# Rows of experts three to eight fetched from memory by indirect transfers, in place of gathering products

### Which function is being tuned?

```python
def moe_swiglu(h, router, w_gate_up, w_down):
    logits = (hf @ router).astype(jnp.float32)
    top_v, top_i = lax.top_k(logits, TOP_K)          # 2 of 8 for each token
    gates = jax.nn.softmax(top_v, axis=-1)
    ...
    for e in range(N_EXPERTS):                       # D_FF_EXPERT = 3584
        out = out + combine[:, e:e + 1] * swiglu(hf, w_gate_up[e], w_down[e])
...
x = layer_norm(DEEPNORM_ALPHA * x + ffn + ple, ln2_g[i], ln2_b[i])
```

### What does the change do?

The normed rows are also stored to a table in memory, with 128 rows of zeros behind them, and the low part of the rows (`xbl`) waits for that store. The index of each slot's token is found an expert earlier. GpSimd fetches the rows of expert three and each later one by an indirect transfer, TensorE transposes them in two groups of four (`turn_rows`), and ScalarE copies them to `picked`. The gathering products in the loop and their picks go; that of the first two experts stays. The loop over pairs becomes one over single experts, and the last two stages stand outside it. The four residual additions move from the last ending to expert two.

```diff
-            def slot_group(y, e, p):
-
-                pe.wait_ge(x_free[(y + 1) % 2], 4 * e + 2 * p + (y + 7) // 2 + 1)
+            def slot_group(y, e, s=0):
+
+                pe.wait_ge(x_free[(y + 1) % 2], 5 * e + (9 + y + s) // 2 + 1)
                 return bank[5 + (y + 1) % 2]
-
-            def gather(p):
-
-                pe.wait_ge(pick_ready, 2 * NB * (p + 1))
-                for q in range(4):
-                    pe.wait_ge(x_free[(q + 1) % 2], 10 * p + (q - 5) // 2 + 1)
-                    gather_rows(bank[5 + (q + 1) % 2], q)
...
-            def middle(it, e, p):
-
-                h0 = it * ESTEPS
-
-                def turn_next(i, y):
-
-                    return lambda: turn_hidden(i, it, y, e, p)
-
-                gate(1, order[("g", 1)], it, h0 + 2, turn_next(0, 1))
-                down(0, order[("d", 0)], it)
-                psx = slot_group(2, e, p)
-                pe.wait_ge(pickw_ready, NB * (it + 1))
+            def turn_pick(y, n, e, s):
+
+                psx = slot_group(y, e, s)
+                pe.wait_ge(pickw_ready, NB * (n + 1))
                 for b in range(NB):
                     mm = pe.transpose(psx[:, b * P:(b + 1) * P], pickw[:, b, :], ident)
                 mm.then_inc(x_full, 1)
+
+            def turn_rows(it, e):
+
+                for j in range(2):
+                    psx = slot_group(6 + j, e)
+                    pe.wait_ge(rows_gathered, 16 * it)
+                    for n in range(4):
+                        mm = pe.transpose(psx[:, n * P:(n + 1) * P], slot_rows[:, (4 * j + n) * P:(4 * j + n + 1) * P], ident)
+                    mm.then_inc(x_full, 1)
+
+            def middle(it, e, s=0, rows=True, final=False):
+
+                h0 = it * ESTEPS
+                late = -2 if final else 0
+
+                def turn_next(i, y):
+
+                    return lambda: turn_hidden(i, it, y, e, s if y <= 5 else late)
+
+                gate(1, order[("g", 1)], it, h0 + 2, turn_next(0, 1))
+                down(0, order[("d", 0)], it)
+                turn_pick(2, it + 1, e, s)
                 up(1, order[("u", 1)], it, h0 + 2, turn_next(1, 3))
                 down(1, order[("d", 1)], it)
                 gate(2, order[("g", 2)], it, h0 + 4, turn_next(2, 4))
                 down(2, order[("d", 2)], it)
                 up(2, order[("u", 2)], it, h0 + 4, turn_next(3, 5))
                 down(3, order[("d", 3)], it)
-                gate(3, order[("g", 3)], it, h0 + 6, turn_next(4, 6))
+                if rows and not final:
+                    turn_rows(it, e)
+                gate(3, order[("g", 3)], it, h0 + 6, turn_next(4, 8))
                 down(4, order[("d", 4)], it)
-                up(3, order[("u", 3)], it, h0 + 6, turn_next(5, 7))
-
...
             pe.wait_ge(first_lo, 4)
             pe.wait_ge(staged, 4)
             gate(0, order_first[("g", 0)], 0, None)
+            turn_pick(-1, 0, -1, 2)
+            turn_pick(0, 0, -1, 2)
             up(0, order_first[("u", 0)], 0, None)
-            middle(0, -1, 0)
-            ending(0, 0)
-            middle(1, 0, 0)
+            middle(0, -1, 2, rows=False)
+            ending(0)
+            middle(1, 0)
             pe.wait_ge(pass_ready, 1)
-            pairs = pe.value_load(npass[0:1, 0:1], min_val=NE // 2 - 1, max_val=NE - 1)
-            with pe.Fori(0, pairs) as pair:
-                gather(pair + 1)
-                with pe.Fori(0, 2) as h:
-                    e = 2 * pair + h + 1
-                    ending(e, pair + 1)
-                    middle(e + 1, e, pair + 1)
-            ending(2 * pairs + 1, pairs, True)
+            more = pe.value_load(npass[0:1, 1:2], min_val=NE - 1, max_val=2 * NE - 1)
+            inner = pe.value_load(npass[0:1, 0:1], min_val=NE - 2, max_val=2 * NE - 2)
+            with pe.Fori(1, inner) as e:
+                ending(e)
+                middle(e + 1, e)
+            ending(inner)
+            middle(more, inner, final=True)
+            ending(more, True)
...
-            def stage(p):
-
-                act.wait_ge(xg_lo, 4 * p - 2)
-                for q in range(4):
-                    act.wait_ge(x_full, 20 * p - 5 + q + 1 + EARLY)
-                    for h in range(2):
-                        act.activation(gathered[:, 1 - h, 2 * q:2 * q + 2, :], halves(5 + (q + 1) % 2)[:, :, h * P:(h + 1) * P],
-                                       ACT.Copy).then_inc(staged, 1)
-                    act.wait_ge(staged, 8 * p - 4 + 2 * q + 2)
-                    act.nop().then_inc(x_free[(q + 1) % 2], 1)
-
-            def rows_hi(e, p, second):
+            def take_slots(y, n, e, s):
+
+                turned = slot_group(y, e, s)[:, 0:2 * P].rearrange("p (a b) -> p a b", a=2)
+                if not isinstance(n, int) or n:
+                    act.wait_ge(rows_known, n)
+                act.activation(slotw[:], turned, ACT.Identity, accum_out=next_gate).then_inc(spread_ready, 1)
+                act.activation(spread[:], turned, ACT.Sign).then_inc(spread_ready, 1)
+                act.wait_ge(spread_ready, 2 * n + 2)
+                act.nop().then_inc(x_free[(y + 1) % 2], 1)
+
+            def move_gate():
+
+                act.activation(slot_gate, next_gate, ACT.Copy).then_inc(gate_moved, 1)
+
+            def stage(it, e):
+
+                act.wait_ge(xg_lo, 2 * it)
+                for j in range(2):
+                    rows_ = slot_group(6 + j, e)[:, :].rearrange("p (k n) -> p k n", k=4)
+                    act.activation(picked[:, 4 * j:4 * j + 4, :], rows_, ACT.Copy).then_inc(staged, 1)
+                    act.wait_ge(staged, 2 * it + 2 + j + 1)
+                    act.nop().then_inc(x_free[(7 + j) % 2], 1)
+
+            def rows_hi(e):
 
                 split_used(act, order[("u", 3)] + 1, e * EXPERT_UNITS)
-                act.wait_ge(staged, 8 * p + 4)
+                act.wait_ge(staged, 2 * e + 4)
                 for half in range(2):
-                    src = gathered.rearrange("p a c n -> p (a c n)")[:, bass.ds(second * -D + (D + half * 512), 512)]
-                    act.activation(xgh[:, 4 * half:4 * half + 4, :].rearrange("p a b -> p (a b)"), src, ACT.Copy).then_inc(xg_ready, 1)
+                    part = slice(4 * half, 4 * half + 4)
+                    act.activation(xgh[:, part, :], picked[:, part, :], ACT.Copy).then_inc(xg_ready, 1)
...
+                act.wait_ge(gate_moved, e + 1)
...
+                    act.wait_ge(ye_hi, 2 * e + 2)
+                    move_gate()
 
             some_hi("u", 0, 0, 2, 0, order_first)
             hidden_tanh(0, 0, order_first[("g", 0)], 0)
+            take_slots(-1, 0, -1, 2)
+            slot_group(0, -1, 2)
+            act.nop().then_inc(x_free[1], 1)
+            move_gate()
...
+                    pool.dma_start(table[SEQ:], blank[:, 0:D]).then_inc(sums_zeroed, 16)
...
+                    for b in range(NB):
+                        pool.wait_ge(ln_ready, 2 * NB + b + 1)
+                        pool.dma_start(table[b * P:(b + 1) * P], xb[:, b, :]).then_inc(rows_stored, 16)
...
-            with pool.Fori(1, others + 1) as m:
-                pool.wait_ge(ye_hi, 2 * m)
-                pool.wait_ge(rows_known, m)
-                pool.tensor_tensor(row_of_slot[:], row_less[:], all_rows[:], ALU.add).then_inc(rows_ready, 1)
+
+            def scatter():
+
+                pool.indirect_dma_start(sums, bass.IndirectOffsetOnAxis(row_now[:], 0), ye[:], None,
+                                        compute_op=ALU.add).then_inc(scattered, 16)
+
+            pool.wait_ge(rows_known, 1)
+            pool.tensor_tensor(row_now[:], row_less[:], all_rows[:], ALU.add).then_inc(rows_ready, 1)
+            pool.wait_ge(rows_known, 2)
+            pool.tensor_tensor(row_next[:], row_less[:], all_rows[:], ALU.add).then_inc(rows_ready, 1)
+            pool.wait_ge(rows_ready, 2)
+            pool.nop().then_inc(old_ready, 1)
+            pool.nop().then_inc(now_ready, 1)
+            pool.nop().then_inc(now_ready, 1)
+            pool.wait_ge(ye_hi, 2)
+            scatter()
+            pool.wait_ge(scattered, 16)
+            with pool.Fori(3, others + 2) as v:
+                pool.wait_ge(old_ready, v - 2)
+                pool.wait_ge(staged, 2 * v - 2)
+                pool.wait_ge(rows_known, v)
+                pool.tensor_tensor(row_new[:], row_less[:], all_rows[:], ALU.add).then_inc(rows_ready, 1)
                 pool.wait_ge(pass_ready, 1)
-                pool.wait_ge(rows_ready, m)
-                pool.indirect_dma_start(sums, bass.IndirectOffsetOnAxis(row_of_slot[:], 0), ye[:], None,
-                                        compute_op=ALU.add).then_inc(scattered, 16)
-                pool.wait_ge(scattered, 16 * m)
+                pool.wait_ge(rows_ready, v)
+                pool.indirect_dma_start(slot_rows[:], None, table, bass.IndirectOffsetOnAxis(row_new[:], 0)).then_inc(rows_gathered, 16)
+                pool.wait_ge(rows_gathered, 16 * (v - 2))
```

(180 more changed lines are left out.)

11 lines of the change are left out of this document (5 added, 6 removed).

### What did one profiled run look like?

How to read it: one execution, slowest core, us unless ns; L and a number is a source line. 1 busy time by engine, 2 the same in 40 slices (tenths; PEclk the granted TensorE clock), 3 DMA queues, 4 the chain that set the end, 5 groups by cost and what they waited for, 6 DMA issues and landing times.

```text
span 1588.2 us, 24116 instructions
## 1 busy us (share of the span) xinstructions
PE 1561.8 (98%) x9040; PEld 1328.3 (84%) x9040; DVE 1339.3 (84%) x1292; ACT 1001.0 (63%) x915; POOL 185.0 (12%) x175
## 2 busy tenths in 40 slices
PE   9999999999999999999999999999999999999996
PEld 6989799999899978888888888888888888888784
DVE  8997766555688788999998899898999998999898
ACT  8445444343645437677777767767777777767773
POOL 3000149940300000001001001001001001001000
PEclk9999999999999999999999999999999999999998
DMA  7445865554344568999999999999999998999993
GB/s 238 158 130 177 296 225 187 191 187 137 118 133 137 209 229 295 367 361 357 405 360 326 400 371 351 406 355 335 390 363 359 405 371 330 389 367 360 369 403 113
DMA packets 171176, 462.98 MB, mean 292 GB/s; under 512 B 7798, under 2 KB 61079, under 8 KB 170600
## 3 DMA queue, kind: packets, MB, share of 16 engines
q1 hardware_dynamic: 168472, 450.87, 77.8%
q0 software_dynamic: 2496, 11.17, 2.7%
q10 hardware_dynamic: 144, 0.05, 0.0%
HBM read 454.20 MB, written 7.86 MB: 291 GB/s over the span
## 4 chain that ended last, share of the span: by engine, by line
PE 91%; DVE 4%; DMA 2%; issue 2%; ACT 1%; ACTq 0%; DVEq 0%; POOL 0%; POOLq 0%
PE psum L745 21%; PE psum L747 21%; PE psum L746 21%; PE psum L752 6%; PE psum L753 6%; PE psum L754 6%; PE psum L855 3%; PE psum L1216 1%; PE psum L881 1%; DMA ring<-in_moe_gu 1%; DVE wl L476 1%; DMA ring<-in_w_out 1%; ACT wh L470 1%; PE psum L812 1%; PE psum L903 0%
## 5 line engine op out<-in xcount | busy, mean ns | idle before, releaser
L476 DVE TENSOR_TENSOR wl<-ring,wh 128x2048 fp32r<-128x2048 f32 x269 | 610.2, 2288 | 72.9 <-ACT wh L470 70.3
L470 ACT ACTIVATE wh<-ring 128x2048 fp32r<-128x2048 f32 x307 | 580.0, 1913 | 126.9 <-PE psum L747 75.8
L746 PE MATMUL psum<-wl,xgh 128*128 128x512 f32 x896 | 349.3, 390 | 0.0
L745 PE MATMUL psum<-wh,xgh 128*128 128x512 f32 x704 | 281.2, 399 | 1.4 <-DVE wl L476 0.8
L747 PE MATMUL psum<-wh,xgl 128*128 128x512 f32 x704 | 275.1, 391 | 0.0
L746 PEld LDWEIGHTS psum<-wl,xgh 128*128 128x128 f32 x896 | 168.5, 188 | 32.5
L746 PE MATMUL psum<-wl,hidh 128*128 128x512 f32 x448 | 174.6, 390 | 0.0
L745 PE MATMUL psum<-wh,hidh 128*128 128x512 f32 x440 | 172.2, 391 | 2.4 <-DVE wl L476 1.7
L747 PE MATMUL psum<-wh,hidl 128*128 128x512 f32 x440 | 171.8, 390 | 0.0
L476 DVE TENSOR_TENSOR wl<-ring,wh_spare 128x2048 fp32r<-128x2048 f32 x72 | 164.6, 2286 | 4.1 <-ACT wh_spare L470 4.1
L745 PEld LDWEIGHTS psum<-wh,xgh 128*128 128x128 f32 x704 | 132.3, 188 | 32.1 <-DVE wl L476 3.8
(11 more groups left out here) (446 smaller groups left out, 2787.1 us busy)
## 6 DMA issues: line engine op xcount, KB each, us to landing
ring<-in_moe_gu SPq DMA_DIRECT2D x224, 1024.0 KB, 7.4
ring<-in_moe_dn SPq DMA_DIRECT2D x112, 1024.0 KB, 7.8
ring<-in_w_in SPq DMA_DIRECT2D x25, 1024.0 KB, 5.4
ring<-in_w_gu SPq DMA_DIRECT2D x22, 1024.0 KB, 5.1
ring<-in_w_dn SPq DMA_DIRECT2D x11, 1024.0 KB, 4.9
ring<-in_w_out SPq DMA_DIRECT2D x8, 1024.0 KB, 6.0
ring<-in_w_pg SPq DMA_DIRECT2D x8, 1024.0 KB, 5.1
ring<-in_w_ba SPq DMA_DIRECT2D x4, 1024.0 KB, 5.1
```

The lines of the kernel that those rows point to most:

```text
L470: eng.activation(parts(u)[0], ring[:, ring_slot(u), :], ACT.Copy).then_inc(hi_ready, 1)
L476: eng.tensor_tensor(lo, ring[:, ring_slot(u), :], hi.bitcast(F32), ALU.subtract).then_inc(lo_ready, 1)
L745: pe.matmul(dst, ah, bh, start=first, stop=False, skip_group_check=True)
L746: pe.matmul(dst, ah, bl, start=False, stop=False, skip_group_check=True)
```

### How fast was the old version?

| | |
|---|---|
| time, median of 3 runs | 1588.74 us (1588.7 to 1588.88) |
| profiled execution | 1589.99 us, span 1588.2 us |
| busy in the span | TensorE 98%, VectorE 84%, ScalarE 63%, GpSimd 12% |
| chain that ended last | TensorE 91%, VectorE 4%, DMA 2%, issue 2% |
| granted clock of TensorE, 709 to 1435 us | 1.00 |
| ScalarE waiting for a weight transfer (waits, 620 us on) | 3.8, 2.1, 0.6 and 0.2 us by kind |
| longest piece of the chain after 620 us | 14.47 us, a transfer into the ring, from 1477.30 |
| indirect add to `sums`, issue to landing | 12.4 us, median of 7 |

### Did it help?

New time over old: 1.0304, so slower.

The change made the kernel slower: 1637.9 us median of 4 runs (1636.79 to 1639.47) against 1588.81 us for the kernel before (median of 4, 1588.70 to 1594.01), ratio 1.0304 (95% interval 1.0292 to 1.0316). The prediction was 1582 us with a range of 1577 to 1588 us; the sign and the range both missed.

The account below looks back on a forecast made before the run. TensorE was taken to bound the expert stage. Its net -6.9 us, about -2 us at the end, +1 us in expert two and +1.5 us in the first expert sum to -6.4 us: 1582 us, range 1577 to 1588.

Parts of the forecast that it names:

- TensorE sets the time: Expert stage: TensorE bounds the kernel, busy 241.60 of 241.97 us over two experts; net change on TensorE -6.9 us.
- three small terms of VectorE's: VectorE: about -2 us at the end, +1 us in expert two, +1.5 us in the first expert.
- the fetch was in time: Row fetches in the expert stage: over 30 us between index and use, so no cost was booked.
- Gathers removed: TensorE: three gathers of 32 products go, 4.25 us each, 12.7 us of its own time.
- Additions to each expert: TensorE, six experts: two groups of four transposes each, 0.44 us a group, 5.3 us for twelve.
- Expert one: First expert: slot search and two picks on VectorE ahead of the hidden rows, where TensorE already waits: +1.5 us.
- The two transposed picks: TensorE: two more transposed picks, added at 0.5 us.
- Residual additions: Leaving VectorE's last stretch gains about 2 us; in expert two, 4.9 us of work against 11 us idle costs +1 us.
- The rival named: Transfers are the true limit: 0.5 MB more an expert adds 1.4 us six times, about 1596 us; chance of slower 0.12.

### Why was the prediction wrong?

**The main cause.** ScalarE takes its work in the order in which it is written. The change put its two copies of the turned rows ahead of weight units that it could round already, and the copies need transposes that TensorE does only after the third down product. ScalarE waited 6.7 us for them in each of six experts, TensorE then had no split weights for 5.5 to 5.6 us, and its next 6 to 12 products ran at the 1.2 GHz level. That is 6.7 to 7.9 us an expert, 42.8 us of the 47.4 us by which the span grew. Two runs show it from both sides: with only the copies moved behind the next three weight units the kernel took 1592.19 us instead of 1637.9; and the kernel before, with nothing but a wait of this kind on ScalarE in each of eight experts, went from 1589.65 to 1643.27 us (1589.65 is the kernel before on the chip of these runs; beside the kernel after it took 1588.81). With store and fetches taken out and the copies left in place it still took 1638.27 us.

The Trainium skill says in "PSUM — Partial Sum Buffer", section "Engine vs sequencer instructions", that ScalarE's queue, like VectorE's and GpSimd's, is strict FIFO. The trace agrees: roundings that waited at most 0.80 us for TensorE in the kernel with the copies moved stood 6.67 us behind a copy that waited for its transposes.

**Step that failed: "TensorE sets the time", taken as a sum of TensorE's own durations.** TensorE was busy 241.60 of 241.97 us over two experts, and the forecast booked, but for three small terms of VectorE's, only what the change takes from or adds to TensorE. But it was busy because ScalarE and VectorE had split the next weights ahead of it. That lead was no term of the forecast, and it shrinks when either of them waits for TensorE. The copies were only 1.31 us of work; their wait was the cost. The forecast looked at whether the fetch was in time (it was, some 30 us early) and not at where the reader of the transposes stands.

**The lower clock was no term of the sum.** Behind the stop of 5.61 us in expert two, six products took 2.70 us at a granted clock of 0.50, where six at full clock take 1.4 us (0.23 us each): 1.3 us more. In the other five experts it was 1.5 to 2.5 us, 11.0 us over the six. The Trainium skill, "TensorE: Matmul & The Clock Gate", section "What's actually happening", gives the clock's two levels as 1.2 and 2.4 GHz and has it fall when the engine idles. The trace agrees with spacings of 0.43 and 0.23 us.

**Gathers removed: right.** 4.25 us of TensorE each was forecast, 12.7 us for three. With the copies moved, the products on the two sides of a gather's place are 4.19, 4.22 and 4.22 us nearer than in the kernel before, 12.6 us.

**Additions to each expert: too small.** The forecast had 0.88 us of transposes an expert, and nothing for the slot search moved forward on VectorE. With the copies moved, against the kernel before, the transposes put TensorE's next products 0.89 us later, as forecast. Where the search now stands ahead of the hidden rows they come another 0.68 us later, and 0.35 us come back where it had stood: 1.2 us an expert. Behind the place of a gather TensorE also waits for the low part of the next expert's rows, 0.47 us at the second and third place. A pair of experts takes 240.74 against 241.97 us: the gain of the whole idea is 1.2 us a pair, not the 2.5 us that 4.25 less two times 0.88 gives.

**Expert one: +1.5 us forecast, +2.5 measured.** The slot search and two picks stand on VectorE from 630.11 to 631.41 us in the kernel after, ahead of the hidden rows, as forecast. TensorE then waited 1.76 us for a low part where it had waited 0.45 us, 1.3 us more. The two transposed picks, which the forecast booked apart at 0.5 us, lie in the same stretch and took 0.45 us. The part not forecast is ScalarE's: its own work on the slots stands from 617.46 to 618.6 us ahead of the next weight units, and TensorE's products behind it come about 0.6 us later.

**Residual additions: -2 us right, +1 us wrong.** The end gained 2.1 us, but expert two lost 3.0 us, where VectorE's idle time was thought to take most of it. The kernel with the copies moved took 1592.19 us, the one with the additions put back as well 1590.63 us.

**The rival named was not what happened.** Transfers as the true limit would have given 1596 us. With the copies moved they ran at 375 GB/s, against 369 before, and TensorE had 1.24 us of idle time in two experts.

So even with the stops gone the idea is worth nothing here: 1592.19 us against 1589.65, ratio 1.0015 (1.0005 to 1.0024). In the traces the span is 2.6 us longer: 2.9 us are lost ahead of the parting of the normed rows and 2.4 us in expert one; the seven experts behind give back 1.9 us and the end 0.8 us.

### What carries over to other kernels?

When an engine is busy all the time because others prepare its work ahead, do not sum its durations alone: for each new instruction on the preparing engines ask what it waits for, when that comes, and what stands behind it in the queue. An instruction that waits for the consumer belongs behind as much independent preparation as the buffers can hold; here the same 1.3 us of copies cost 6.7 to 7.9 us an expert in one place and waited for nothing three units later. A wait added alone to the kernel before is a cheap way to price such a place.

### What did the runs show of the hardware?

Behind a stop of 4.42 us in the kernel before with a wait added, TensorE's next twelve products were 0.43 us apart, at a granted clock of 0.50; behind its eight stops of 4.40 to 4.42 us 8 to 12 products were slow. In the kernel after, stops of 5.46 to 5.60 us were followed by 6 to 12 slow products, and stops of 1.23 to 1.76 us by none. So a longer stop did not make more products slow, and in the kernel after the lower clock cost 1.3 to 2.5 us behind nearly equal stops.

An indirect fetch of 128 rows of 4 KB landed 6.3 to 7.7 us after its issue, in a kernel whose transfers moved 352 GB/s over two experts.

Up to the parting of the normed rows, ahead of the expert layer, all four kernels that carry the change's code were 1.9 to 2.9 us later than the kernel before, the one without its stores among them; the kernel before with the added wait was 0.3 us later. So the stores are not the cause. In the kernel after 2.2 us of it build up between 230 and 391 us, in the dense layer's loop. The products of 256 columns with a ring unit's low part (L757, before L754), over half of them there, have a mean of 284 or 285 ns in the four kernels and 280 ns in the other two. No edit of the change lies in that loop; what makes it slower stays open.
